# Own-token products with the tokens stationary in 32-column tiles of the array

## The edit

A stationary operand is now the 80 tokens of one k block, in groups of 32, 32 and 16 columns, each in a 32-column tile of the array and so on its own partitions of the bank. The weights move, 512 columns for a k step, in jobs of 128. A round is four products: columns of one block for the three groups, and in the fourth tile the last 128 columns for one of the groups. Three rounds make up 80x512. The result has tokens on the partitions; ScalarE and VectorE copy it to `stage`, from where TensorE transposes it, 128 columns at a time, into another bank. This turn is placed after the next unit's products, or at once where `settle()` is called. Units are twice as wide (512 columns, two chunks), the fillers are placed half as often, and the weights are packed anew. In the FFN, SiLU and the product with `up` are applied before the turn, so two blocks are transposed for each four of weights. The padding to 96 tokens is gone.

```diff
+PW, PACK = 512, 384
+GROUPS = ((0, 32), (32, 64), (64, OWN))
...
+class Packed(Unit):
+    readers, signals = 2, 4
...
+    def pe(self, pe):
...
+        k, steps = 0, sum(self.c.width(n) // PW for n in self.ns)
+        for n in self.ns:
+            self.c.landed(pe, n)
+            for i in range(self.c.width(n) // PW):
+                x = self.lhs(k)
+                for block in range(PACK // P):
+                    cols, ends = slice(block * P, (block + 1) * P), []
+                    for lo, hi in GROUPS:
+                        ends.append(pe.matmul(self.bank[lo:hi, cols], x[:, lo:hi], self.c.plain_part(n, i, cols),
+                                              start=(k == 0 and block == 0), stop=(k == steps - 1 and block == 2)))
+                    lo, hi = GROUPS[block]
+                    last = pe.matmul(self.bank[96:96 + hi - lo, cols], x[:, lo:hi], self.c.plain_part(n, i, slice(PACK, PW)),
+                                     start=(k == 0 and block == 0), stop=(k == steps - 1 and block == 2))
+                k += 1
+            for end in ends + [last]:
+                end.then_inc(self.c.full if n == self.ns[-1] else self.c.own_read, 1)
...
-    def own_unit(n, engine, take, flat, waits=(), engine_waits=()):
-
-        unit = Weighted(c, n, None, engine, None, waits, engine_waits)
-        acc = unit.bank[:, 0:2 * WIDE].rearrange("p (b t) -> p b t", b=2)
-        def products(pe):
-            for b in range(2):
-                last = product(pe, acc[:, b], lambda k: c.plain_part(n, k, slice(b * P, (b + 1) * P)), wide(flat), KT)
-            return last
...
+    class Turned:
...
+        def turn(self, blocks_n, engine, take, engine_waits):
+            def turns(pe, bank):
+                for b in range(blocks_n):
+                    last = pe.transpose(bank[:, b * OWN:(b + 1) * OWN], self.rows[:, b * P:(b + 1) * P], ident[0:OWN, 0:OWN])
+                return last
+            self.unit = unit(turns, engine, lambda eng, bank: take(eng, blocks(bank[:], blocks_n)), (self.packed.taken,), engine_waits)
...
+    class Kept(Packed):
...
+        def act(self, act):
+            self.filled(act)
+            self.turned.room(act)
+            act.activation(self.turned.rows[:, 0:PACK], self.bank[0:OWN, 0:PACK], ACT.Copy).then_inc(self.free, 1)
+
+        def dve(self, dve):
+            self.filled(dve)
+            self.turned.room(dve)
+            for g, (lo, hi) in enumerate(GROUPS):
+                last = dve.tensor_copy(self.turned.rows[lo:hi, PACK:PW], self.bank[96:96 + hi - lo, g * P:(g + 1) * P])
+            last.then_inc(self.free, 1)
+
+    def own_unit(ns, engine, take, flat, waits=(), engine_waits=()):
+
+        return Turned(ns, lambda k: flat[:, k * OWN:(k + 1) * OWN], PW // P, engine, take, waits, engine_waits)
...
     def fill(k):
 
-        for _ in range(k):
+        credit[0] += k
+        while credit[0] >= 2 and fillers:
+            credit[0] -= 2
             name, u = fillers.pop(0)
             keep.setdefault(name, []).append(u())
...
+            act.activation(rows[:, 0:2 * P], self.bank[0:OWN, 0:2 * P], ACT.Silu).then_inc(S("ffn_gate"), 1)
...
+            dve.tensor_tensor(rows[:, P:2 * P], rows[:, P:2 * P], rows[:, PACK:PW], ALU.mult)
+            dve.tensor_tensor(rows[:, 0:P], rows[:, 0:P], self.bank[0:OWN, 2 * P:PACK], ALU.mult)
...
-        while 0 < split < len(c.split_chunks) and split <= before and c.split_chunks[split] <= step.n + 2:
+        while 0 < split < len(c.split_chunks) and split <= before and c.split_chunks[split] <= step.n + (1 if step.n in c.last_unit and c.chunks[step.n][0] == "own" else 2):
```

More of the change, by code:

```diff
@@ L133, in __init__ @@
         self.free = [self.sem("bank_free%d" % b) for b in range(self.RING)]
-        self.full = self.sem("unit_full")
+        self.full, self.full_count = self.sem("unit_full"), 0
         self.raw = self.sb("w_raw", [P, self.RAW, KT * CW])
@@ L138, in __init__ @@
         self.hi_done, self.lo_done, self.ada_read = self.sem("w_hi_done"), self.sem("w_lo_done"), self.sem("ada_read")
+        self.own_read, self.own_chunks, self.ada_chunks = self.sem("own_read"), 0, 0
         self.split_no, self.read_early, self.split_chunks = {}, {}, []
@@ L168, in width @@
     def width(self, n):
-        return {"down": NF // 2 * P, "small": KT * SMALL_W}.get(self.chunks[n][0], KT * CW)
+        what = self.chunks[n]
+        if what[0] == "down":
+            return min(4, NF - 4 * what[2]) * PW
+        return KT * SMALL_W if what[0] == "small" else KT * CW
     def columns_of(self, n):
-        return {"down": P, "small": SMALL_W}.get(self.chunks[n][0], CW)
+        return {"down": PW, "own": PW, "ffn": PW, "small": SMALL_W}.get(self.chunks[n][0], CW)
     def part(self, part, n, k, cols):
@@ L194, in slot_free @@
         elif old >= 0:
-            eng.wait_ge(self.full, self.last_unit[old] + 1)
+            eng.wait_ge(self.full, self.last_unit[old])
     def landed(self, eng, n):
@@ L211 @@
 class Unit(Step):
-    readers = 1
+    readers, signals = 1, 1
     def __init__(self, core, waits=()):
@@ L218, in __init__ @@
         self.u = len(core.units)
+        core.full_count += self.signals
+        self.full_at = core.full_count
         self.b = self.u % core.RING
@@ L234, in filled @@
     def filled(self, eng):
-        eng.wait_ge(self.c.full, self.u + 1)
+        eng.wait_ge(self.c.full, self.full_at)
     def taken(self, eng):
@@ L276, in __init__ @@
         self.n = n
-        core.last_unit[n] = self.u
+        core.last_unit[n] = self.full_at
     def pe(self, pe):
@@ L284, in pe, with __init__ @@
         super().pe(pe)
+class Packed(Unit):
+    readers, signals = 2, 4
+    def __init__(self, core, ns, lhs, waits=()):
+        super().__init__(core, waits)
+        self.ns, self.lhs = ns, lhs
+        for n in ns[:-1]:
+            core.own_chunks += 1
+            core.read_early[n] = (core.own_read, 4 * core.own_chunks)
+        core.last_unit[ns[-1]] = self.full_at
+    def pe(self, pe):
+        if self.before:
+            pe.wait_ge(self.free, self.before)
+        for wait in self.waits:
+            wait(pe)
+        k, steps = 0, sum(self.c.width(n) // PW for n in self.ns)
[14 more added lines that the diff above has]
+                end.then_inc(self.c.full if n == self.ns[-1] else self.c.own_read, 1)
 class Do(Step):
@@ L375, in layer @@
     x_cm, gr, mo, res = own8("x_cm"), own8("gr"), own8("mo"), own8("gla_qk_then_x")
-    ROOM = KT * OWN + WIDE - OWN
+    ROOM = KT * OWN
     def blocks(flat, n=KT):
         return flat[:, 0:n * OWN].rearrange("p (k t) -> p k t", k=n)
-    def wide(flat):
-        return lambda k: flat[:, k * OWN:k * OWN + WIDE]
     h_flat, z_flat, mq_flat = [sb(name, [P, ROOM]) for name in ("h_own", "z", "mq")]
@@ L440, in act @@
             if self.no >= c.SPLIT:
-                act.wait_ge(c.full, c.last_unit[c.split_chunks[self.no - c.SPLIT]] + 1)
+                act.wait_ge(c.full, c.last_unit[c.split_chunks[self.no - c.SPLIT]])
             for _, w in self.halves:
@@ L479, in joined @@
         return dve.tensor_reduce(dst, acc.rearrange("p b s t -> p b t s"), AX, ALU.add)
-    def own_unit(n, engine, take, flat, waits=(), engine_waits=()):
-        unit = Weighted(c, n, None, engine, None, waits, engine_waits)
-        acc = unit.bank[:, 0:2 * WIDE].rearrange("p (b t) -> p b t", b=2)
-        def products(pe):
-            for b in range(2):
-                last = product(pe, acc[:, b], lambda k: c.plain_part(n, k, slice(b * P, (b + 1) * P)), wide(flat), KT)
-            return last
[L489 to L492, removed]
+    stage = sb("stage", [OWN, 2, PW])
@@ new lines, in layer, with settle, __init__, room @@
+    staged, pending = [], []
+    def settle():
+        while pending:
+            pending.pop(0)()
+    class Turned:
+        def __init__(self, ns, lhs, blocks_n, engine, take, waits=(), engine_waits=(), packed=None):
+            self.slot = len(staged) % 2
+            self.old = staged[-2] if len(staged) > 1 else None
+            staged.append(self)
+            self.rows = stage[:, self.slot, :]
+            self.packed = (packed or Kept)(c, ns, lhs, waits)
+            self.packed.turned = self
+            add(self.packed)
+            settle()
+            pending.append(lambda: self.turn(blocks_n, engine, take, engine_waits))
+        def room(self, eng):
+            if self.old is not None:
+                self.old.filled(eng)
+        def turn(self, blocks_n, engine, take, engine_waits):
[4 more added lines that the diff above has]
+            self.unit = unit(turns, engine, lambda eng, bank: take(eng, blocks(bank[:], blocks_n)), (self.packed.taken,), engine_waits)
+        def filled(self, eng):
+            self.unit.filled(eng)
+        def taken(self, eng):
+            self.unit.taken(eng)
@@ L535, in head_pool @@
         pool.memset(c_act[:], 0.0)
-        for flat in (h_flat, z_flat, mq_flat, gvo_all):
```

(92 more changed lines are left out.)

## The program it belongs to

```python
mod = silu(c) @ p['w_ada'] + p['b_ada']
(z, xbc, dt_raw, gq, gk, gv, gr, glr, mq, mk, mv, mi, mf, mo, br) = split(h @ p['w_in'], idx)   # z, gq, gr, mq, mo, br
...
merged = (g[:, :, 0] * (y_a @ p['w_br_ssd']) + g[:, :, 1] * (y_b @ p['w_br_gla'])
          + g[:, :, 2] * (y_c @ p['w_br_ml']))                                                  #
mix = merged @ p['w_out']                                                                       #
x = x + g1 * _rmsnorm(mix, p['g_post_mix'])
h = _rmsnorm(x, p['g_pre_ffn']) * (1.0 + sc2) + sh2
f = (silu(h @ p['w_ffn_gate']) * (h @ p['w_ffn_up'])) @ p['w_ffn_down']                         #
```

## Baseline

| quantity | value |
|---|---|
| median of the timed runs | 814.29 us (813.37 to 818.18, 3 runs) |
| span of the profiled execution, slowest core | 810.6 us (its own timed value is not listed) |
| spans of the 8 cores | 798.4 to 810.6 us |
| mean granted TensorE clock, dies 0 and 1 | 0.943, 0.936 |
| TensorE busy | 751.0 us, 93% |
| TensorE weight loads busy | 691.3 us, 85% |
| VectorE / ScalarE busy | 28% / 18% |
| data moved | 140.78 MB, mean 174 GB/s |
| share of the chain that ended last: TensorE / DMA | 86% / 6% |

### Profiler output for the unedited kernel

How to read it: one execution, slowest core, us unless ns; L and a number is a source line. 1 busy time by engine, 2 the same in 40 slices (tenths; PEclk the granted TensorE clock), 3 DMA queues, 4 the chain that set the end, 5 groups by cost and what they waited for, 6 DMA issues and landing times.

```text
span 810.6 us, 15714 instructions; the slowest of 8 cores (798.4 to 810.6 us)
## 1 busy us (share of the span) xinstructions
PE 751.0 (93%) x6016; PEld 691.3 (85%) x6016; DVE 223.6 (28%) x464; ACT 145.0 (18%) x319; POOL 53.0 (7%) x77
## 2 busy tenths in 40 slices
PE   1659999999999799999999999999999989989996
PEld 0347779999899689999897999999999968989996
DVE  2253663544422532231133122111211131000001
ACT  2031554220411122211211030111000000000000
POOL 0351010001400200000001000000000000000000
PEclk9959789999999999999899999989889977989999
DMA  8971244435822443425205535154549853999893
GB/s 258 341 258 59 104 157 155 146 128 203 271 96 97 156 157 120 131 89 184 67 40 152 177 109 166 59 189 165 193 143 289 278 181 114 270 286 304 266 276 113
DMA packets 22621, 140.78 MB, mean 174 GB/s; under 512 B 3973, under 2 KB 4357, under 8 KB 7574
## 3 DMA queue, kind: packets, MB, share of 16 engines
q1 hardware_dynamic: 22550, 139.78, 52.7%
HBM read 135.20 MB, written 4.57 MB: 172 GB/s over the span
## 4 chain that ended last, share of the span: by engine, by line
PE 86%; DMA 6%; DVE 3%; issue 1%; POOL 1%; ACT 1%; DVEq 1%; POOLq 0%; SPq 0%; ACTq 0%
PE bank L458 35%; PE bank L498 12%; PE bank L500 11%; PE bank L499 11%; DMA w_raw<-in_weights 6%; PE bank L1989 5%; PE bank L564 3%; PE bank L1831 2%; PE bank L1798 1%; POOL front L686 1%; DVE rs L1362 1%; PE bank L1601 1%; PE bank L1410 1%; PE bank L1371 0%; PE bank L1769 0%
## 5 line engine op out<-in xcount | busy, mean ns | idle before, releaser
L498 PE MATMUL bank<-w_hi,acts 128*112 128x256 f32 (+1 forms) x560 | 162.1, 290 | 0.0
L500 PE MATMUL bank<-w_hi,acts 128*112 128x256 f32 (+1 forms) x560 | 156.7, 280 | 0.0
L499 PE MATMUL bank<-w_lo,acts 128*112 128x256 f32 (+1 forms) x560 | 156.6, 280 | 0.0
L458 PEld LDWEIGHTS bank<-h_own,w_raw 128*128 128x128 f32 x960 | 119.0, 206 | 3.4 <-issue 3.3
L458 PE MATMUL bank<-h_own,w_raw 128*128 128x96 f32 x960 | 121.1, 290 | 0.0
L458 PE MATMUL bank<-gvo,w_raw 128*128 128x96 f32 x832 | 99.4, 284 | 4.2 <-DMA w_raw<-in_weights 2.8
L458 PEld LDWEIGHTS bank<-gvo,w_raw 128*128 128x128 f32 x832 | 98.6, 201 | 5.5 <-issue 5.4
L498 PEld LDWEIGHTS bank<-w_hi,acts 128*112 128x112 f32 (+1 forms) x560 | 95.0, 170 | 9.1 <-issue 8.7
L499 PEld LDWEIGHTS bank<-w_lo,acts 128*112 128x112 f32 (+1 forms) x560 | 95.4, 170 | 1.1 <-issue 0.7
L500 PEld LDWEIGHTS bank<-w_hi,acts 128*112 128x112 f32 (+1 forms) x560 | 95.1, 170 | 0.0
L448 DVE TENSOR_TENSOR w_lo<-w_raw,w_hi 128x1024 fp32r<-128x1024 f32 (+1 forms) x42 | 49.8, 1226 | 71.0 <-ACT w_hi L443 70.7
(11 more groups left out here) (348 smaller groups left out, 762.7 us busy)
## 6 DMA issues: line engine op xcount, KB each, us to landing
w_raw<-in_weights SPq DMA_DIRECT2D x112, 1024.0 KB, 7.1
w_raw<-in_weights SPq DMA_DIRECT2D x16, 704.0 KB, 5.7
front<-in_x SPq DMA_DIRECT2D x2, 1056.0 KB, 9.7
ml_s<-in_s_mlc SPq DMA_DIRECT2D x1, 1024.0 KB, 11.5
out_ssd<-states SPq DMA_DIRECT2D x1, 1024.0 KB, 11.8
out_gla<-gla_s SPq DMA_DIRECT2D x1, 1024.0 KB
out_mlc_p<-states SPq DMA_DIRECT2D x2, 512.0 KB
out_mlc_s<-ml_s SPq DMA_DIRECT2D x2, 512.0 KB
```

Source lines behind the costliest of these rows:

```text
L458: last = pe.matmul(out, lhs(k), rhs(k), start=(k == 0), stop=(k == steps - 1))
L498: pe.matmul(out, lhs(0, k), rhs(0, k), start=(k == 0), stop=False)
L499: pe.matmul(out, lhs(0, k), rhs(1, k), start=False, stop=False)
L500: last = pe.matmul(out, lhs(1, k), rhs(0, k), start=False, stop=(k == steps - 1))
```

## Timing with the edit

New time over old: 1.0669, so slower.

| quantity | before | after |
|---|---|---|
| median of the timed runs | 815.87 us (6 runs) | 869.97 us (6 runs) |
| ratio of the times, with its 95% interval | | 1.0669 (1.0615 to 1.0723) |
| span of the profiled execution, slowest core | 810.6 us | 864.6 us |
| TensorE busy | 751.0 us, 93% | 734.2 us, 85% |

The change made the kernel 6.7% slower. The forecast was 781 us, between 758 and 818.

The account below looks back on a forecast made before the run. The prediction took the kernel to be bound by TensorE, busy for 93% of the span. Its sum was 814 - 66 (products) + 15 (transposes) + 8 (awaited turns) + 8 (weight waits) + 2 (fillers) = 781 us, between 758 and 818.

Parts of the forecast that it names:

- the first term of the sum: Own-token products: a k step of four blocks takes 0.72 us instead of 0.93; over 316 this takes away 66 us.
- The way to the slow side that the prediction named: Own-token products: starts and weight loads limit twelve products per k step, 1.35 us each, near 950 us; slower by over 1%: 0.16.
- The transposes: TensorE's turns of the results: 122 added transposes, at most 0.19 us each and 0.12 in a row, 15 us.
- The eight places where a turned result is awaited at once: Eight places where the turn is awaited at once: about 1 us each, 8 us added.
- Waits for weights: Gate/up stage, DMA engines 98% busy: TensorE's need rises by a quarter, so about 8 us of gain become waits.
- Coarser fillers: Filler units placed more coarsely: 2 us added.

## Afterwards

### Why the prediction was wrong

The forecast was 781 us; the kernel took 869.97 us instead of 815.87 us.

**The main cause: TensorE ran out of instructions.** The new products have twelve matmuls per k step (128 rows by 512 columns of weights) instead of four, 48 instructions with their weight loads instead of 16, in 0.65 us instead of 0.93 us. Instructions arrive in packets of 16 KB, 256 instructions each: the traces hold 13,331 instructions of TensorE's stream and 52 packets before the change, 23,602 and 92 after it. The changed kernel uses up such a block in 3.7 to 4.3 us where own-token products follow each other; the next packet's end came 3.6 to 4.5 us (median from gate/up on, core by core) after the block's start, at worst nearly 7 us, and the first instruction mostly another 1.2 to 1.6 us later. In these holes TensorE stood still for 38.9 to 44.9 us on each core, all but 0.8 us of it after 600 us. Joining three jobs of 128 columns into one of 384, with the same tiles, columns, copies and transposes, halves the instructions of these products. The holes vanished, and the undisturbed cores (those whose clock was not held down) went from 845 to 861 us to 799 to 804 us (798 to 811 us before the change). The Trainium skill, "Runtime: NRT & Kernel Launch", section "Instruction fetch mechanics", says that instructions come in blocks of 256, the next one fetched while the current one runs. The trace agrees: the holes stand exactly 256 instructions apart. The same section of the Trainium skill says that the cost of crossing from one block to the next is mostly hidden; 39 to 45 us of holes say otherwise here, and the measurement decides.

**Why the packets were late.** With only an eighth of the gate/up and down weights loaded, the holes of these stages fell from 28 to 34 us to 1 to 3 us, with the number of instructions unchanged; in 70 us of gate/up TensorE was busy for 69.6 us, so starts and weight loads were not the limit. The median time to the packet's end fell to 2.0 to 2.5 us. The transfers of weights delay the packets; whether they do so in the DMA engines or behind them is not shown.

**The step that failed** was the first term of the sum: a k step of 0.72 instead of 0.93 us, times 316 k steps, so 66 us taken away. The rate was right, even cautious: a round of four products takes 0.218 us, a k step 0.655 us. Multiplying it by 316 was wrong, as nothing in the sum stood for the supply of instructions. The rate was taken from two rounds of the adaptive-modulation products, 16 matmul instructions in 1.00 us; in such a burst no block of 256 is used up. In 79 us of gate/up TensorE was busy for 55.9 us, against 75.9 us before; the holes ate the gain and more.

**The way to the slow side that the prediction named was another one.** It had a round of 128 columns held to 0.45 us by starts and weight loads, and an end near 950 us. Rounds took 0.218 us; the loss came between blocks.

**The transposes** were put at 0.12 us each, 15 us in all. Four in the chain take 0.47 to 0.48 us in three places, 0.61 and 0.78 us in two: sized about right. The eight places where a turned result is awaited at once were put at 8 us; TensorE's waits ahead of transposes for the copied rows were 5.4 us on the slowest core.

**Waits for weights** were expected to rise by 8 us. In the changed kernel the holes hid them: its gate/up moved 269 GB/s at a DMA share of 0.85. Before, they were 1 to 4 us. With the holes gone they were 13 to 14 us on the undisturbed cores, and 15 to 18 us with the first filler early as well, at a share of 0.98 and 315 to 327 GB/s. The mechanism was right, the 8 us a half to three quarters of the rise.

**Coarser fillers** were put at 2 us; the wait that they made was about 8 us more. With the units twice as wide, the first filler place stayed empty, and a weight split slid behind ScalarE's exponentials and logarithms. TensorE waited about 11 us near 110 us instead of 1.4 us. With the old rule for the order of splits put back the wait was 8.5 to 11.3 us; with the first place filled again (and jobs of 384) it was 1.4 to 1.8 us.

**The clock was left out of the sum.** The time at the lower of the two levels of TensorE's granted clock (1.2 instead of 2.4 GHz) rose from 98 to 166 us, mean over the cores; TensorE was busy in 77 and 129 us of it. Near 100 us one such stretch of 17 to 21 us lay around TensorE's long wait; it had been 7 to 10 us. With the holes gone the whole was 140 us, 105 us of it busy, and with the first filler early as well 134 us, 110 us of it busy. Work at half clock takes at most twice as long, so half of the rise in that busy time, up to 26 us of the changed kernel, is lost to it by my estimate; up to 12 of the 50 us that came back with the holes are this.

**What stays open.** With jobs of 384 and the first filler early the kernel is 1.3% faster than before (0.9868, 0.9836 to 0.99), still some 20 us over the forecast. On its undisturbed cores TensorE was busy for 706 us, 41 us less than before, but idle for 90 us instead of 57 us (means over cores). Waits for weights explain about 6 us of what is missing, and half clock up to 16 us by my estimate (108 us of work in it instead of 77 us). Up to 520 us it was, core by core, between 2 us behind and 5 us ahead of the kernel before, although in the whole part ahead of the merge there were 26 us to be had: 120 of the 316 k steps, 0.28 us each, less 60 transposes of 0.12 us. Why more work than before falls into half clock was not tried.

### What to carry to other kernels

When a change splits products into smaller ones, divide 256 by the new number of instructions per us, weight loads and semaphore waits included, and compare it with the time from entering a block to the first instruction of the next packet in that stage (here 3.5 us at 48 in 0.65 us, against some 5 to 6 us); a rate read from a burst of 16 instructions does not show this bound. Where one wide instruction can do the work of several narrow ones on the same tile, at the same column count, it cost nothing here (0.645 instead of 0.655 us for a k step) and took this bound away. When queued work is made coarser, check what else is placed by it, such as the splits and loads that follow its order on the other engines.

### What the runs showed of the hardware

- Four products in 32-column tiles of the array run side by side with 128 moving columns too: 0.218 us a round, with eight weight loads in it, where a round of 256 columns took 0.50 us.
- The packet of the next 256 instructions began a median of 2.4 to 3.4 us (by core, from gate/up on) after the current block was entered at a DMA share of about 0.85, and 1.0 to 1.4 us at about 0.22. It took 0.9 us at its shortest, up to 3.4 us.
- TensorE without instructions shows in the profile as idle on "issue" in the middle of a unit, at distances of exactly 256 instructions, while its busy share (76 to 56 of 79 us) and the DMA share (0.96 to 0.85) both fall.
